# Attention stage of a hybrid layer: far keys of both heads first, streams one step later, both halves copied at once

**Profile.** The page is one execution under the profiler, slowest core; times in us unless marked ns, Lnnn a source line. Parts: engine busy times, 40 slices in busy tenths (PEclk is TensorE's granted clock), DMA queues, the critical chain, the costliest instruction groups (busy, mean ns, idle before and its releaser), DMA issues.

```text
span 1487.9 us, 23758 instructions
## 1 busy us (share of the span) xinstructions
PE 1412.5 (95%) x8084; PEld 1163.4 (78%) x8084; DVE 1003.4 (67%) x1895; ACT 735.3 (49%) x1518; POOL 812.0 (55%) x692
## 2 busy tenths in 40 slices
PE   7998899999999788899999999999999999999996
PEld 6986687878777566678878888888887888888875
DVE  5368577778787555523568656666669777777789
ACT  5567477777676767724353433433443323332332
POOL 3310456666562464012465644654658877877887
PEclk9999899999999889999999999999999999999998
DMA  7310312121107541134323343343365444444344
GB/s 233 78 33 22 102 37 67 39 54 54 51 17 175 170 127 51 45 125 136 115 71 112 138 166 112 141 164 112 143 239 196 166 143 162 146 142 155 97 172 170
DMA packets 111744, 174.06 MB, mean 117 GB/s; under 512 B 25961, under 2 KB 83721, under 8 KB 109449
## 3 DMA queue, kind: packets, MB, share of 16 engines
q1 hardware_dynamic: 107696, 141.07, 30.0%
q10 hardware_dynamic: 3928, 31.48, 5.2%
HBM read 118.54 MB, written 53.98 MB: 116 GB/s over the span
## 4 chain that ended last, share of the span: by engine, by line
PE 53%; DVE 4%; issue 2%; POOL 1%; ACT 1%; DVEq 0%; ACTq 0%; POOLq 0%
PE wide L393 10%; PE wide L394 10%; PE wide L395 10%; PE paired L393 7%; PE paired L394 7%; PE paired L395 7%; PE paired L2031 0%; POOL ob_h L2408 0%; PE paired L2334 0%; DVE ob_mT_lo L2422 0%; ACT ob_mT_hi L2352 0%; DVE t_first_T L3024 0%; PE wide L1999 0%; DVE aT_lo L3009 0%; DVE acc L3187 0%
## 5 line engine op out<-in xcount | busy, mean ns | idle before, releaser
L2231 POOL TENSOR_TENSOR wu_lo<-raw_u,wu_hi 128x512 fp32r<-128x512 f32 x64 | 97.9, 1543 | 147.1 <-ACT wu_hi L2226 147.1
L378 POOL TENSOR_TENSOR w_lo<-stage,w_hi 128x512 fp32r<-128x512 f32 (+1 forms) x50 | 64.5, 1305 | 99.0 <-ACT w_hi L373 99.0
L3155 DVE TENSOR_TENSOR acc<-wide,acc 128x512 f32<-128x512 f32 x116 | 79.5, 687 | 46.0 <-PE wide L395 45.8
L393 PE MATMUL paired<-w_hi,aT_hi 128*128 128x512 f32 x256 | 107.2, 419 | 1.4 <-PEq L428 1.4
L1091 ACT ACTIVATE spare<-scores,sl_key 128x768 bf16<-128x768 f32 (+2 forms) x96 | 100.0, 1042 | 10.9 <-DVE sl_key L1197 3.8
L395 PE MATMUL paired<-w_hi,aT_lo 128*128 128x512 f32 x256 | 101.7, 397 | 0.0
L394 PE MATMUL paired<-w_lo,aT_hi 128*128 128x512 f32 x256 | 101.4, 396 | 0.0
L2231 POOL TENSOR_TENSOR wu_lo<-w_sum,wu_hi 128x512 fp32r<-128x512 f32 x60 | 96.5, 1642 | 0.0
L393 PE MATMUL paired<-aT_hi,wu_hi 128*128 128x512 f32 x240 | 95.0, 396 | 1.5 <-DVE acc L3155 1.2
L394 PE MATMUL paired<-aT_lo,wu_hi 128*128 128x512 f32 x240 | 93.6, 390 | 0.0
L395 PE MATMUL paired<-aT_hi,wu_lo 128*128 128x512 f32 x240 | 93.5, 390 | 0.0
(11 more groups left out here) (400 smaller groups left out, 4735.1 us busy)
## 6 DMA issues: line engine op xcount, KB each, us to landing
f_scratch<-f_out ACTq DMA_DIRECT2D x15, 1984.0 KB, 6.1
w_all<-f_scratch SPq DMA_DIRECT2D x32, 896.0 KB, 4.7
raw_u<-in_w_up SPq DMA_DIRECT2D x16, 1024.0 KB, 5.4
raw_d<-in_w_down SPq DMA_DIRECT2D x16, 1024.0 KB, 6.6
stage<-in_w_in SPq DMA_DIRECT2D x32, 256.0 KB, 3.3
stage<-mix_scratch SPq DMA_DIRECT2D x9, 512.0 KB, 4.1
h_scratch<-ob_h SPq DMA_DIRECT2D x9, 512.0 KB, 2.9
fn_h<-h_scratch SPq DMA_DIRECT2D x9, 512.0 KB, 7.8
```

What stands on the lines that cost most here:

```text
L378: self.nc.gpsimd.tensor_tensor(lo, raw, hi.bitcast(F32), ALU.subtract).then_inc(self.lo_done, 1)
L393: nc.tensor.matmul(out, lhs[0], rhs[0], start=first, stop=False, skip_group_check=onto)
L2231: self.nc.gpsimd.tensor_tensor(self.room.wu[1][:, s], self.source(i), self.room.wu[0][:, s].bitcast(F32), ALU.subtract).then_inc(self.lo_d ...
L3155: nc.vector.tensor_tensor(cells, bank, cells, ALU.add).then_inc(added, 1)
```

**Timings so far.**

- time, median of 3 runs: 1489.45 us (1487.51 to 1492.19)
- profiled execution: its own time, span: 1489.72 us, 1487.9 us
- busy TensorE, VectorE, ScalarE, GpSimd, over the span: 95%, 67%, 49%, 55%
- 526 to 542 us: busy TensorE, VectorE, ScalarE; granted clock: 13.16, 10.28, 11.87 us of 16; 1.00
- 542 to 560 us: the same: 14.85, 8.18, 11.70 us of 18; 0.81
- 560 to 580 us: the same: 16.15, 10.10, 15.01 us of 20; 1.00
- 580 to 604 us: the same: 19.37, 13.69, 17.90 us of 24; 1.00
- 604 to 626 us: the same: 18.11, 12.60, 16.07 us of 22; 1.00

**Computes.**

```
score = where(admissible, score, -inf);  sel = top_k(score, n_sel)
logits = einsum('bqgrd,bqkgd->bqgrk', qg, k_sel) * HD**-0.5 + rel_bias[t5_bucket(sel - q_pos)]
p = softmax(where(valid, logits, -inf));  out = einsum('bqgrk,bqkgd->bqgrd', p, v_sel)
```

**Modification.** From tile 5 on (head 40, `SPLIT`) VectorE reads the far parts of both heads first and the near parts after that, and the first logits piece of the next pair waits for the far parts alone. The streams' VectorE and ScalarE work is moved a step later, and so is the scaling of a finished tile's output (`out`). The two halves of a turned head count as one turn with one semaphore step; ScalarE copies them with one instruction where their banks lie side by side, with two where they don't. For tiles 0 to 3, where two heads share a turn, its copies now stand together behind the first exponential of the step. A third buffer for the streams' cached values lets the caches be loaded two steps earlier. The core of the diff:

```diff
-        for dst, name in ((kp, "cache_k"), (vp, "cache_v")):
+        if s >= 3:
+            sp.wait_ge(s_pv, s - 2)
+        for dst, name in ((kp[:, s % 2], "cache_k"), (vp[:, s % 3], "cache_v")):
             src = a[name][0, s].rearrange("(k p) g d -> p k (g d)", p=P)
-            sp.dma_start(dst[:, s % 2], src).then_inc(c_in[s % 2], 16)
+            sp.dma_start(dst, src).then_inc(c_in[s % 2], 16)
 
...
-            s = stream_at(v, 4)
+            s = stream_at(v, 2)
+            if s is not None and s + 2 < NS:
+                caches_in(sp, s + 2)
+            s = stream_at(v, 5)
             if s is not None:
                 sp.wait_ge(s_o, s + 1)
                 r0 = SEQ + s * NEW
                 for h in range(HEADS):
                     sp.dma_start(mix[r0:r0 + NEW, 512 + 64 * h:576 + 64 * h],
                                  os_[h * NEW:(h + 1) * NEW, s % 2, :]).then_inc(s_out[s % 2], 16)
-                if s + 2 < NS:
-                    caches_in(sp, s + 2)
...
-        def keeps(u):
-            for n in (u,) if u < SMALL else (first_turn(u), first_turn(u) + 1):
-                act.wait_ge(p_turned, n + 1)
-                if n >= 8:
-                    act.wait_ge(pv_done, pair_of(n - 8) + 1)
-                w = turned_columns(n)
-                nc.scalar.activation(kept_probs(n)[:, 0:w], bank_of("probs", n)[:, 0:w],
-                                     ACT.Copy).then_inc(p_kept, 1)
+        def keeps(n):
+            act.wait_ge(p_turned, n + 1)
+            if n >= 4:
+                act.wait_ge(pv_done, pair_of(n - 4) + 1)
+            w = turned_columns(n)
+            i, j = halves_of(n)
+            if j == i + 1:
+                nc.scalar.activation(pT[:, n % 4, :, 0:w], every[:, i:j + 1, 0:w], ACT.Copy).then_inc(p_kept, 1)
+            else:
+                nc.scalar.activation(pT[:, n % 4, 0, 0:w], tp[i][:, 0:w], ACT.Copy)
+                nc.scalar.activation(pT[:, n % 4, 1, 0:w], tp[j][:, 0:w], ACT.Copy).then_inc(p_kept, 1)
 
         for v in range(END):
             if v == 0:
                 keep_sample_queries()
-            for b in range(2):
-                if v < NV:
-                    exps(2 * v + b)
-                if 1 <= v <= NV:
-                    keeps(2 * v - 2 + b)
-            if stream_at(v, 0) is not None:
-                keep_keys(stream_at(v, 0))
+            if v < NV:
+                exps(2 * v)
             if stream_at(v, 1) is not None:
-                exp_s(stream_at(v, 1))
+                keep_keys(stream_at(v, 1))
+            if stream_at(v, 4) is not None:
+                keep_probs_s(stream_at(v, 4))
+            if 1 <= v <= NV:
+                keeps(turn_of(2 * v - 2))
+            if v < NV:
+                exps(2 * v + 1)
             if stream_at(v, 2) is not None:
-                keep_probs_s(stream_at(v, 2))
+                exp_s(stream_at(v, 2))
+            if 1 <= v <= NV and 2 * v - 2 >= SMALL:
+                keeps(turn_of(2 * v - 1))
 
...
+        def logits_far(u):
+
             t, h = head(u)
             L = P * (t + 1)
             w = min(L, 2 * P)
@@ -1845,16 +1860,22 @@
                     dve.wait_ge(sl_mask, t)
             dve.wait_ge(qk_done, u + 1)
             if turned_before(u):
-                dve.wait_ge(p_turned, turned_heads(turned_before(u)))
+                dve.wait_ge(p_turned, turns_of(turned_before(u)))
             if u >= 8:
                 dve.wait_ge(exp_done, u - 7)
-            start = HIGHEST
             if L > w:
                 nc.vector.tensor_tensor_reduce(probs_of(u)[:, 0:L - w], logits_of(u)[:, 0:L - w],
                                                mask[t][:, 0:L - w], 0.125, HIGHEST, ALU.add, ALU.min,
                                                mn[:, 0, h:h + 1]).then_inc(far_done, 1)
-                far += 1
-                dve.wait_ge(far_done, far)
+
+        def logits_near(u):
+
+            t, h = head(u)
+            L = P * (t + 1)
+            w = min(L, 2 * P)
+            start = HIGHEST
+            if L > w:
+                dve.wait_ge(far_done, u - FIRST_FAR + 1)
                 start = mn[:, 0, h:h + 1]
             nc.vector.tensor_tensor_reduce(probs_of(u)[:, L - w:L], logits_of(u)[:, L - w:L],
                                            near[:, t % 2, h, 2 * P - w:], 0.125, start, ALU.add, ALU.min,
...
         for v in range(END):
             if v < NV:
-                logits(2 * v)
+                logits_far(2 * v)
+                if 2 * v < SPLIT:
+                    logits_near(2 * v)
+                else:
+                    logits_far(2 * v + 1)
             if summed_at(v) is not None:
                 keep_out(summed_at(v))
-            if stream_at(v, 4) is not None:
-                out_s(stream_at(v, 4))
+            if stream_at(v, 2) is not None:
+                logits_s(stream_at(v, 2))
+            if stream_at(v, 5) is not None:
+                out_s(stream_at(v, 5))
+            if finished_at(v - 1) is not None and v < END - 1:
+                out(finished_at(v - 1))
             if v < NV:
-                logits(2 * v + 1)
+                if 2 * v < SPLIT:
+                    logits_far(2 * v + 1)
+                else:
+                    logits_near(2 * v)
+                logits_near(2 * v + 1)
             for n in MASK_ORDER[2 * v:2 * v + 2]:
                 mask_out(dve, n, mask_s[:] if SELECTED[n] == PT else mask[SELECTED[n]][:])
             if v % 4 == 0 and v:
                 invert(v // 4 - 1)
-            if stream_at(v, 1) is not None:
-                logits_s(stream_at(v, 1))
-            if stream_at(v, 2) is not None:
-                invert_s(stream_at(v, 2))
-            if finished_at(v) is not None:
-                out(finished_at(v))
+            if stream_at(v, 3) is not None:
+                invert_s(stream_at(v, 3))
+        out(PT - 1)
 
...
+        readers = {"query": aqs_kept, "keys": k_kept, "logits": s_lg, "probs": p_kept, "probs second": p_kept,
+                   "turned": s_kept, "out": s_o, "back": oa_done}
 
...
-            if free > 0 and c0 == 0:
+            if u > SPLIT and c0 == 0:
+                pe.wait_ge(far_done, u - FIRST_FAR)
+            elif free > 0:
                 pe.wait_ge(lg_done, free)
...
-            n = first_turn(u)
+            n = turn_of(u)
             if u >= SMALL or u % 2 == 0:
-                halves[:] = [claim("probs", n), claim("probs", n + 1)]
+                claim("probs", n)
+                claim("probs second", n)
             pe.wait_ge(exp_done, u + 1)
             for k in range(t + 1):
                 for r in range(2):
                     q, c = slice(HD * r, HD * (r + 1)), place_of(u, k)
-                    mm = nc.tensor.transpose(halves[r][:, c:c + HD], probs_of(u)[q, k * P:(k + 1) * P], ident[q, q])
-                    if k == t and (u >= SMALL or u % 2 == 1):
-                        mm.then_inc(p_turned, 1)
+                    mm = nc.tensor.transpose(tp[halves_of(n)[r]][:, c:c + HD], probs_of(u)[q, k * P:(k + 1) * P], ident[q, q])
+            if u >= SMALL or u % 2 == 1:
+                mm.then_inc(p_turned, 1)
 
...
-            if stream_at(v, 2) is not None:
-                turn_s(stream_at(v, 2))
+            if stream_at(v, 3) is not None:
+                turn_s(stream_at(v, 3))
```

More of the change, by code:

```diff
@@ L205, in hybrid_layer_kernel @@
             wide = [bank(f"wide{i}", D) for i in range(2)]
-            paired = [bank(f"paired{i}", D) for i in range(2)]
-            narrow = [x[:, 512 * i:512 * (i + 1)] for x in paired for i in range(2)]
+            quad = bank("paired", 2 * D)
+            paired = [quad[:, D * i:D * (i + 1)] for i in range(2)]
+            narrow = [quad[:, 512 * i:512 * (i + 1)] for i in range(4)]
             with ExitStack() as ctx:
@@ L217, in hybrid_layer_kernel @@
                 attention = attention_programs(
-                    nc, ctx, wide, narrow, a, sem, ident, ring, mask_out, store_queries, aq_d, q_d, akT, kT, score, toep_d,
+                    nc, ctx, wide, quad, a, sem, ident, ring, mask_out, store_queries, aq_d, q_d, akT, kT, score, toep_d,
                     spare, bias_s, mix, cv_pf, cv_s, w_out, under, stage)
@@ L1549, in retention_programs, with attention_programs @@
     return Programs(sync_first, sync, scalar, gpsimd, vector, tensor), mask_out, store_queries
-def attention_programs(nc, ctx, wide, narrow, a, sem, ident, ring, mask_out, store_queries, aq_d, q_d, akT, kT, mask, toep_d,
+def attention_programs(nc, ctx, wide, quad, a, sem, ident, ring, mask_out, store_queries, aq_d, q_d, akT, kT, mask, toep_d,
                        spare, bias_s, mix, cv_pf, cv_s, w_out, w_mix, w_raw):
@@ L1562, in attention_programs @@
     bias = sb("bias", [P, HEADS, 2 * P])
-    pT = sb("pT", [P, 8, 512])
+    pT = sb("pT", [P, 4, 2, 512])
     qT = sb("qT", [P, 2, 2, 4, P], F32R)
@@ L1566, in attention_programs @@
     near = sb("near", [P, 2, HEADS, 2 * P])
```

(54 more changed lines are left out.)

**Estimate beforehand.** The prediction took the stage as a loop between TensorE, VectorE and ScalarE, with TensorE nearest its limit. Terms of -4 (caches), -3 (tiles 0 to 4) and +5 us (tiles 5 to 7) gave -2 us: 1487.5 us, range 1480 to 1495.

**Outcome.** About level: a run takes 0.31% more time than it did.

The changed kernel takes 1495.22 us (median of 18 runs, 1489.79 to 1498.27) against 1490.29 us of the kernel before beside it (18 runs, 1486.33 to 1492.43). The ratio is 1.0031 (95% interval 1.0021 to 1.0041): slower by about 4.6 us (the two medians lie 4.93 apart).

The account below looks back on a forecast made before the run.

Parts of the forecast that it names:

- this loop: From tile 5 on, far part to far part over exponential, copies and second turn: 4.71 us before, about 5.45 after.
- The plain step: In tile 6, far part to far part: forecast to grow from 4.71 to about 5.45 us.
- its terms: 1.40 + 0.8 us to the exponential, 1.12 to the copies, about 0.95 for both halves, 1.21 to the next far part.
- the cache's wait: TensorE's 4.8 us of waiting for a stream's cache: caches come two steps earlier, about 4 us gained.
- 3 us in tiles 0 to 4: Gain because VectorE no longer stands at a step's end until TensorE finishes the streams' logits or the turned output.
- 5 us are lost: Net loss over the steps of tiles 5 to 7, part of whose old length was VectorE's waiting.
- the old waits of VectorE: VectorE's waiting, counted as part of the old length of the steps of tiles 5 to 7; no separate size given.
- The prediction's own way to slower: All twelve late steps pay the full 0.75 us ScalarE wait and the streams' pieces, a cache wait returns: 1495 us; slower 0.22.
- the gain of the earlier logits: From tile 5 on the far parts release the first logits piece about 1.1 us earlier, and its waits vanish.

**Why the prediction was wrong.**

The main cause of the slowdown is a queue on ScalarE. In each step (two heads of a tile) the exponential of the first head stands ahead of the copies of a head of the pair before, which TensorE has turned (transposed) meanwhile; in the changed kernel such a head lies ready at 602.99 us and is copied from 604.28, when the exponential has ended. ScalarE takes them in this order though the copies could go first. That order is old. From tile 5 on the change put the far part of the other head (the keys before the last 256), and the streams' and output's pieces, in front of that exponential. They delay those copies, the second turn on TensorE waits for them, and the second logits piece, with it the whole next step, waits for that turn. With nothing but that exponential moved behind the copies, the changed kernel takes 1480.38 us instead of 1495.22 (ratio to before 0.9938 instead of 1.0031), and the late part of the stage, from the turned output of tile 3 to that of tile 7, shrinks from 88.77 to 71.71 us; it was 74.87 before.

The prediction named this loop, from VectorE's far part over exponential, copies and second turn to the next far part, and sized what it costs too small. Forecast were 1487.5 us, no change that matters, in a range of 1480 to 1495; measured are 1495.22 us and a ratio of 1.0031 (1.0021 to 1.0041). Point by point:

- *The plain step grows from 4.71 to about 5.45 us in tile 6, because the exponential starts 0.8 us later and the second turn needs both halves copied.* Right, though its terms add up to 5.48. The trace shows 5.30 us, in the order that was forecast. Releasing each half by itself again took this step to 4.93 us and the kernel from a ratio of 1.0031 to 0.9995, so the need of both halves is real. The Trainium skill ("Perfetto Trace Analysis", Optimizing Scalar/DVE Operations) says that where ScalarE is not saturated but causes bubbles on other engines, breaking up instructions may let work be completed sooner; this run agrees, with those 0.36%.
- *About 4 us are won on the cache's wait and 3 us in tiles 0 to 4, where VectorE no longer stands at a step's end.* The sum of 7 was near: from the turned output of tile 0 to that of tile 3 the stage is 6.00 us shorter. But most of it came another way. Idle time of TensorE fell by 1.11 us there (9.71 to 8.60); the other 4.89 us are the same matmuls done faster (busy 44.20 to 39.31 us) at a mean granted clock of 1.00 instead of 0.88. In the kernel before, the lower clock stood behind waits that the change removes: behind a stop of 2.94 us for a cache the stretch from 519.68 to 523 us had a clock of 0.65, and behind stops of 1.78 and 1.67 us of the first logits piece those from 542.75 to 547 and from 554.22 to 559 us had 0.72 and 0.64. So the waits were rightly named, and their worth came mostly through the clock, which the prediction left out; that the sum was near is in part luck.
- *Over the steps of tiles 5 to 7, 5 us are lost.* This is the step that failed: the late part lost 13.90 us. The loop's own growth, 0.74 us in each of twelve steps, is 8.9 us already; the prediction let the old waits of VectorE pay for the difference. They did go, 12.0 us of them, but TensorE was idle 4.69 us longer all the same. Two things had no term in it.
  - The pieces of the streams and of the output. The prediction noted that they stand inside the loop and gave them no price of their own. In the eleven late steps that can be timed from far part to far part, the two plain ones lost 0.59 and 0.85 us, 1.44 together, near the 0.74 each that was forecast; the nine with a piece lost the other 12.56 of 14.00. With the pieces moved behind both near parts (the last 256 keys) of a step the kernel took 1487.38 us. One of them, the scaling of a stream's output, 0.28 us three times, cost the most: it waits for TensorE's last product of the step before, 1.21, 1.00 and 2.19 us, and all that stands behind it waits too. Moved alone it brought the kernel to 1490.92 us; of the late part 0.68 us came back as idle time and 5.89 as busy time.
  - The clock. The late part ran at full clock before and at a mean of 0.88 after: 9.21 of its 13.90 us are a longer busy time for the same matmuls, only 4.69 are idle time. Not all of the 9.21 was lost: the plain step of tile 6, which took 5.30 us with TensorE busy for 4.98 of them at a clock of 0.82, took 5.28 us with 4.00 busy at 1.00 in the kernel with one other piece moved. In the longest step the lower clock does lie in the chain. Behind a stop of 2.25 us before 597.50, the stretch from 598.6 to 602.3 us has a granted clock of 0.54, nearly all of it at the lower of the two levels, 1.2 GHz: a product with the values that takes 1.75 us at 2.4 GHz takes 3.16 there, and the scaling of a stream's output waits behind it.
    The Trainium skill ("TensorE: Matmul & The Clock Gate", HAM oscillation) describes this pattern, waits (there for a DMA) between bursts of matmuls after which the next burst runs at half clock, and prices it at half of the time spent there. By that page, as an estimate, a mean of 0.88 over 88.77 us is 21.3 us at the lower level (0.12 x 2 x 88.77) and costs 10.7; the longer busy time in the trace, 9.21, is near that.

The prediction's own way to slower gave 1495 us, almost the measured time: a full 0.75 us and the pieces' price in all twelve late steps, and a cache wait that returns. The first two are near what the traces show; but no cache wait returned, and the clock wasn't in it, so the close agreement of the number is luck.

The parts of the loss don't add. The far-first order put alone into the kernel before lengthened the late part by 3.78 us (time ratio 1.0027), the change without it by 2.58 us (ratio 0.9969), both together by 13.90. All of them lengthen one chain, and in the trace of the whole change the longer stops are followed by the lower clock. That the stops cause the clock's fall is read from the order of things in these traces; no run held one fixed and moved the other. The clock is not all of the loss: two executions of each kernel had the same mean clock over their whole length, 0.988, and there the changed one took 1489.79 and 1490.10 us, the one before 1486.18 and 1486.38. It was not tried either whether the exponential behind the copies would pay without the far-first order; as it brought the late part below that of the kernel before (71.71 against 74.87), some of what it gained may not have been lost by the change.

The forecast that the gain of the earlier logits would be "eaten by a wait of the second turn for ScalarE" held. In the late part the first logits piece waited 12.0 us for VectorE before and not at all after, and the turns waited instead.

**What to carry to other kernels.**

When an operation is moved later on one engine, write down what stands behind it in the queue of the engine that reads it: the cost here was not in the exponential that came late but in the copies queued behind it, and one swap of two operations on ScalarE turned 0.31% slower into 0.62% faster. Before a small operation is put into a chain that every step goes round, look at what it waits for and not at how long it takes: 0.28 us three times cost about 5.5 us, and most of that showed as slower matmuls and not as idle time. And price a new stop of TensorE at more than its length, because the matmuls after it may run at the lower clock.

**What the runs showed of the hardware.**

TensorE's busy time moved with the granted clock by more than its idle time did: in the late part by 9.21 us, against 4.69. In the kernel before, a stop of 1.84 us that ended at 507.13 us was followed by a granted clock of 0.50 from 507.2 to 510.2 us; in the changed kernel one of 1.59 us that ended at 605.33 us was followed by 0.55 from 605.3 to 608.5 us. With the exponential behind the copies no wait of TensorE in the late part was longer than 1.2 us, and the clock there was 1.00 throughout. The length of one stop doesn't settle it: stops of 1.55 us (the kernel before, ending at 620.95) and 1.52 us (the changed one, ending at 618.75) were followed by 1.00 for the next 3 us.

One copy over two adjoining PSUM banks saved little: one of 896 columns took 0.90 us, while two of 448 columns, back to back, took 0.98 us from the first start to the last end.
